# Hybrid decoder layer on eight cores: order of loads, norms and transposes at the start of the first FFN

## The edit

The head takes four chunks instead of three (in all four FFNs). In the first FFN, squares, roots, norms, transposes and copies of a quarter are set by tables among the pairs of the quarter before, two tiles at a time; the transposes of the first norm go to PSUM banks 4 and 5. The queue of SyncE no longer waits for the first up weights before it issues tiles 4 to 7; GpSimd waits for tile 3 before it issues the weights of chunks 1 to 3, and for tile 11 before the down weights. The computation of lambda (VectorE and ScalarE) moves from the first quarter into the first chunks of the body.

```diff
--- before.py
+++ after.py
@@ -25,12 +25,21 @@
 GROUPS = [range(0, 6), range(6, 10), range(10, 16), range(16, 22)]
 NG = len(GROUPS)
 GROUP_OF = [g for g, grp in enumerate(GROUPS) for _ in grp]
-NHEAD = 3
+NHEAD = 4
 NWG = 4
 
 FFN_ORDER = [(c, tq) for tq in range(4) for c in range(NHEAD)] + [(c, tq) for c in range(NHEAD, NCH) for tq in range(4)]
 FFN_POS = {ct: i for i, ct in enumerate(FFN_ORDER)}
 NIT = len(FFN_ORDER)
+SQUARE_AFTER = {(2, 0): (4, 5), (3, 0): (6, 7), (0, 1): (8, 9), (1, 1): (10, 11), (0, 2): (12, 13), (1, 2): (14, 15)}
+ROOT_AFTER = {(2, 0): (4, 2), (3, 0): (6, 2), (1, 1): (8, 4), (1, 2): (12, 4)}
+TURN_AFTER = {(3, 0): (4, 5, 6, 7), (2, 1): (8, 9), (3, 1): (10, 11), (2, 2): (12, 13), (3, 2): (14, 15)}
+NORM_BEFORE = {(3, 0): "n4 n5", (2, 1): "n8 n9", (2, 2): "n12 n13"}
+NORM_AFTER = {(3, 0): "c4 n6 c5 n7 c6 c7", (2, 1): "c8 n10 c9 n11", (3, 1): "c10 c11", (2, 2): "c12 n14 c13 n15",
+              (3, 2): "c14 c15"}
 LAMBDA_INIT = 0.8 - 0.6 * math.exp(-0.3 * 0)
 PI = math.pi
 PIC = 3.1415925
@@ -316,6 +325,10 @@
     pt7 = pb[7].bitcast(BF16)[:, 0:512].rearrange("p (j e) -> p j e", j=4)
     pq = pall[:, 4:7, 0:387].rearrange("p b (s e) -> p b s e", e=129)
 
+    def pt_of(tn, t):
+        return pt[2 if tn == 0 else tn % 3][t % 2]
     def sem(name):
         return es.enter_context(nc.semaphore(name))
 
@@ -397,7 +410,6 @@
         sp_gain(e, 0)
         for t in range(1, 4):
             sp_x(e, 0, t)
-        e.wait_ge(d_wu[0], 16)
         for t in range(4, 8):
             sp_x(e, 0, t)
         for a, b in ((perm, c_perm), (maskb, c_mask.rearrange("p (a b) -> p a b", a=5)), (invf, c_invf)):
@@ -458,11 +470,16 @@
             e.wait_ge(pe_s, end_of(f // 2, 6))
             e.wait_ge(pe_pj, 96 * (f // 2 + 1))
         for c in range(NHEAD):
+            if f == 0 and c == 1:
+                e.wait_ge(d_x[3], 16)
             pool_gate_up(e, f, c)
 
     def pool_ffn_body(e, f):
         if f % 2:
             e.wait_ge(pe_s, end_of(f // 2, 7))
+        if f == 0:
+            e.wait_ge(d_x[11], 16)
         for c in range(NHEAD):
             pool_down(e, f, c)
         for c in range(NHEAD, NCH):
@@ -580,7 +597,7 @@
         elif tn > 0:
             e.wait_ge(act_silu, 2 * (tn // 3) * NIT)
         for dc in range(8):
-            ins = e.transpose(pt[tn % 3][k][:, dc * 128:(dc + 1) * 128], hb[:, k, dc * 128:(dc + 1) * 128], ident[:])
+            ins = e.transpose(pt_of(tn, t)[:, dc * 128:(dc + 1) * 128], hb[:, k, dc * 128:(dc + 1) * 128], ident[:])
         ins.then_inc(pe_tr, 1)
 
     def pe_gate_up(e, f, c, tq):
@@ -616,14 +633,12 @@
                                rhs=wd_r[:, cc % 6, dh * 512:(dh + 1) * 512], start=cc == grp[0], stop=cc == grp[-1])
             ins.then_inc(pe_down, 1)
 
-    def pe_ffn_head(e, f, tn, turned):
-
+    def pe_ffn_head(e, f, tn):
+        if f == 0:
+            for t in range(4):
+                pe_turn(e, tn, t)
         for tq in range(4):
-            for t in range(max(turned, 4 * tq), 4 * tq + 4):
-                if t == 4 * tq and tq > 0:
-
-                    e.wait_ge(act_silu, f * NIT + FFN_POS[NHEAD - 1, tq - 1] + 1)
-                pe_turn(e, tn, t)
             pe_hT_block(e, tn, 4 * tq + 3)
             if f % 2 == 1 and tq == 0:
                 e.wait_ge(dve_o, 32 * (f // 2 + 1))
@@ -632,6 +647,9 @@
                 pe_hT_block(e, tn, NT - 1)
             for c in range(NHEAD):
                 pe_gate_up(e, f, c, tq)
+                if f == 0:
+                    for t in TURN_AFTER.get((c, tq), ()):
+                        pe_turn(e, tn, t)
 
     def pe_ffn_body(e, f):
         for c in range(NHEAD, NCH):
@@ -880,7 +898,7 @@
     def _(e):
         e.wait_ge(dve_init, 1)
         for s in range(NSEQ):
-            pe_ffn_head(e, 2 * s, 3 * s, 0 if s == 0 else NT)
+            pe_ffn_head(e, 2 * s, 3 * s)
             pe_ffn_body(e, 2 * s)
             for b in range(NT + 2):
                 if b < NT:
@@ -893,7 +911,7 @@
                     pe_out_block(e, s, b)
                 if b >= 2:
                     pe_turn(e, 3 * s + 2, b - 2)
-            pe_ffn_head(e, 2 * s + 1, 3 * s + 2, NT)
+            pe_ffn_head(e, 2 * s + 1, 3 * s + 2)
             pe_ffn_body(e, 2 * s + 1)
             for b in range(NT + 2):
                 if b < NT:
@@ -943,7 +961,7 @@
     def act_turn(e, tn, t):
 
         e.wait_ge(pe_tr, tn * 16 + t + 1)
-        e.copy(out=hT[:, :, t * 128:(t + 1) * 128], in_=pt[tn % 3][t % 2].rearrange("p (c t) -> p c t", c=8)).then_inc(act_hT, 1)
+        e.copy(out=hT[:, :, t * 128:(t + 1) * 128], in_=pt_of(tn, t).rearrange("p (c t) -> p c t", c=8)).then_inc(act_hT, 1)
 
 
 
@@ -994,10 +1012,14 @@
             if f % 2 == 1 and i == 0:
                 e.wait_ge(pool_add, 64 * (f // 2 + 1))
             e.activation(out=sg[:, k, :], in_=pb[k], func=AF.Silu).then_inc(act_silu, 1)
-            if f == 0 and c == 0 and tq < 3:
-                for t in range(4 * tq + 4, 4 * tq + 8):
+            if f == 0 and (c, tq) == (NHEAD, 3):
+                e.wait_ge(dve_init, 3)
+                e.activation(out=lams[:, 2:4], in_=lams[:, 0:2], func=AF.Exp).then_inc(act_lam, 1)
+            if f == 0:
+                for t in SQUARE_AFTER.get((c, tq), ()):
                     act_square(e, 0, t)
-                act_root(e, 0, 4 * tq + 4, 4)
+                if (c, tq) in ROOT_AFTER:
+                    act_root(e, 0, *ROOT_AFTER[c, tq])
             if f > 0 and f % 2 == 0 and i < NT:
                 act_final_square(e, f // 2 - 1, i)
                 if i % 4 == 3:
@@ -1079,8 +1101,6 @@
         e.wait_ge(dve_init, 1)
         for t in range(4):
             act_stat(e, 0, t)
-        e.wait_ge(dve_init, 3)
-        e.activation(out=lams[:, 2:4], in_=lams[:, 0:2], func=AF.Exp).then_inc(act_lam, 1)
         for s in range(NSEQ):
             act_ffn(e, 2 * s)
             for b in range(NT + 2):
@@ -1122,7 +1142,7 @@
     def dve_turn(e, tn, t):
         e.wait_ge(pe_tr, tn * 16 + t + 1)
         e.tensor_copy(out=hT[:, :, t * 128:(t + 1) * 128],
-                      in_=pt[tn % 3][t % 2].rearrange("p (c t) -> p c t", c=8)).then_inc(dve_hT, 1)
+                      in_=pt_of(tn, t).rearrange("p (c t) -> p c t", c=8)).then_inc(dve_hT, 1)
 
     def dve_y_block(e, f, g, b):
         if g == 0 and f % 2 == 0:
@@ -1154,17 +1174,23 @@
         e.scalar_tensor_tensor(out=ostage[:, t % 4, :], in0=x_sb[:, t, :], scalar=rstd[:, 1, t:t + 1], in1=gain_f,
                                op0=ALU.mult, op1=ALU.mult).then_inc(dve_fo, 1)
 
-    def dve_ffn_head(e, f, tn, turned):
+    def dve_first_norm(e, steps):
+        for step in steps.split():
+            if step[0] == "n":
+                dve_norm_block(e, 0, int(step[1:]))
+            else:
+                dve_turn(e, 0, int(step[1:]))
+    def dve_ffn_head(e, f):
+        if f == 0:
+            dve_first_norm(e, "n0 n1 c0 n2 c1 n3 c2 c3")
         for tq in range(4):
-            for t in range(max(turned, 4 * tq), 4 * tq + 5):
-                if t < min(NT, 4 * tq + 4):
-                    dve_norm_block(e, tn, t)
-                if t > max(turned, 4 * tq):
-                    dve_turn(e, tn, t - 1)
-            if f == 0 and tq == 0:
-                dve_lambda(e)
             for c in range(NHEAD):
+                if f == 0:
+                    dve_first_norm(e, NORM_BEFORE.get((c, tq), ""))
                 dve_gate(e, f, c, tq)
+                if f == 0:
+                    dve_first_norm(e, NORM_AFTER.get((c, tq), ""))
                 dve_late_final(e, f, c, tq)
 
     def dve_late_final(e, f, c, tq):
@@ -1177,6 +1203,10 @@
         for c in range(NHEAD, NCH):
             for tq in range(4):
                 dve_gate(e, f, c, tq)
+                if f == 0 and (c, tq) == (NHEAD, 0):
+                    dve_lambda(e)
+                if f == 0 and (c, tq) == (NHEAD + 1, 3):
+                    dve_lambda_end(e)
                 dve_late_final(e, f, c, tq)
                 if f % 2 == 0 and 6 <= c < 10:
                     dve_table(e, f // 2, c - 6, tq)
@@ -1385,6 +1415,8 @@
         e.wait_ge(dve_init, 2)
         e.reduce_sum(out=lams[:, 0:1], in_=lamt[:, 0, :], axis=AX.X)
         e.reduce_sum(out=lams[:, 1:2], in_=lamt[:, 2, :], axis=AX.X).then_inc(dve_init, 1)
+    def dve_lambda_end(e):
         e.wait_ge(act_lam, 1)
         e.tensor_tensor(out=lams[:, 0:1], in0=lams[:, 3:4], in1=lams[:, 2:3], op=ALU.subtract).then_inc(dve_init, 1)
         e.wait_ge(dve_init, 4)
@@ -1396,7 +1428,7 @@
         e.memset(onesb[:], 1.0)
         e.memset(epsc[:], EPS).then_inc(dve_init, 1)
         for s in range(NSEQ):
-            dve_ffn_head(e, 2 * s, 3 * s, 0 if s == 0 else NT)
+            dve_ffn_head(e, 2 * s)
             dve_ffn_body(e, 2 * s)
             for b in range(NT + 1):
                 if b < NT:
@@ -1409,7 +1441,7 @@
                     dve_out_block(e, s, b)
                 if b >= 1:
                     dve_norm_block(e, 3 * s + 2, b - 1)
```

(2 more changed lines are left out.)

## What the kernel has to compute

```python
x = x + 0.5 * swiglu(rmsnorm(x, ffn1_norm), ffn1_gate, ffn1_up, ffn1_down)   # 1024 -> 2816 -> 1024
proj = rmsnorm(x, mix_norm) @ w_in
a = diff_attention(...)        # 4 heads, causal; needs lam = exp(lq1.lk1) - exp(lq2.lk2) + lambda_init
b = dilated_attention(...)     # 8 heads, three windows and dilations
x = x + concat(a, b) @ w_out
x = x + 0.5 * swiglu(rmsnorm(x, ffn2_norm), ffn2_gate, ffn2_up, ffn2_down)
return rmsnorm(x, final_norm)

def swiglu(x, w_gate, w_up, w_down): return (silu(x @ w_gate) * (x @ w_up)) @ w_down
def rmsnorm(x, g): return x * rsqrt(mean(x * x) + eps) * g
```

## Baseline

| what | value |
|---|---|
| three timed runs | 3228.95, 3478.16 and 3643.93 us (median 3478.16) |
| the profiled execution | 3228.63 us |
| its span, slowest core | 3227.0 us (all cores 3216.6 to 3227.0) |
| busy share of the span: TensorE, VectorE, ScalarE, GpSimd | 89%, 45%, 35%, 16% |
| chain that ended last: TensorE, VectorE, issue, ScalarE, DMA | 76%, 9%, 7%, 4%, 2% |
| TensorE busy in 0 to 60 us, 60 to 120 us, 120 to 200 us | 18.5, 40.1, 79.6 us |

### Profiler output for the unedited kernel

One profiled execution on the slowest core, in us unless ns is written; L12 is line 12 of the kernel. 1 busy time (PEld: TensorE's weight loads), 2 busy tenths in 40 slices (PEclk: granted clock), 3 DMA queues, 4 the chain that ended last, 5 costly groups with the idle time before them and its releaser, 6 DMA issues.

```text
span 3227.0 us, 53347 instructions; the slowest of 8 cores (3216.6 to 3227.0 us)
## 1 busy us (share of the span) xinstructions
PE 2875.2 (89%) x17906; PEld 1425.9 (44%) x18192; DVE 1460.1 (45%) x2225; ACT 1121.5 (35%) x1766; POOL 503.2 (16%) x576
## 2 busy tenths in 40 slices
PE   4899999888777799999999999988877779999998
PEld 2344444434444444444444444444444444444444
DVE  2345325677444442333254523357764445234235
ACT  3211115455555551110272110355555556301114
POOL 0010010444223000100000100024332220000010
PEclk8899999999988899999999999999999979999999
DMA  6232030101001301321356422100100031112132
GB/s 154 40 55 36 16 53 11 21 13 17 11 11 29 55 27 27 59 40 23 62 150 191 66 40 43 20 11 15 17 11 11 11 53 27 27 29 45 25 53 105
DMA packets 62610, 138.04 MB, mean 43 GB/s; under 512 B 7952, under 2 KB 8080, under 8 KB 62352
## 3 DMA queue, kind: packets, MB, share of 16 engines
q0 software_dynamic: 47232, 86.00, 17.0%
q1 hardware_dynamic: 15120, 48.60, 4.6%
HBM read 203.79 MB, written 16.78 MB: 68 GB/s over the span
## 4 chain that ended last, share of the span: by engine, by line
PE 76%; DVE 9%; issue 7%; ACT 4%; DMA 2%; POOL 1%; DVEq 0%; SPq 0%; ACTq 0%; another core or an unknown queue 0%; POOLq 0%
PE pall L594 18%; PE pall L600 18%; PE pall L615 17%; PE pall L668 7%; PE pall L781 3%; PE pall L830 3%; ACT U L1036 2%; PE pall L709 2%; PE pall L673 2%; DVE U L1241 1%; PE pall L796 1%; PE pall L583 1%; PE pall L724 1%; DVE hb L1119 1%; DVE U L1296 1%
## 5 line engine op out<-in xcount | busy, mean ns | idle before, releaser
L996 ACT ACTIVATE U<-pall 128x512 f32<-128x512 f32 x352 | 209.8, 597 | 1411.3 <-PE pall L594 1405.9
L594 PE MATMUL pall<-hT,U 128*128 128x512 bf16 x2759 | 673.0, 385 | 24.0 <-ACT U L996 13.7
L600 PE MATMUL pall<-hT,U 128*128 128x512 bf16 x2761 | 664.6, 381 | 5.5 <-DVE U L1145 2.6
L1145 DVE TENSOR_TENSOR U<-U,pall 128x512 bf16<-128x512 f32 x352 | 241.9, 688 | 930.2 <-PE pall L600 892.8
L615 PE MATMUL pall<-U 128*128 128x512 bf16 x2752 | 611.8, 379 | 3.4
L1036 ACT ACTIVATE U<-pall 128x1024 bf16<-128x1024 f32 (+1 forms) x472 | 427.6, 934 | 235.3 <-PE pall L709 164.8
L1136 DVE SCALAR_TENSOR_TENSOR x_sb<-pall,x_sb 128x512 f32<-128x512 f32 x512 | 351.9, 691 | 207.5 <-PE pall L615 188.7
L594 PEld LDWEIGHTS pall<-hT,U 128*128 128x128 bf16 x2816 | 277.8, 99 | 360.2 <-issue 36.1
L600 PEld LDWEIGHTS pall<-hT,U 128*128 128x128 bf16 x2816 | 277.0, 98 | 340.3 <-issue 12.4
L615 PEld LDWEIGHTS pall<-U 128*128 128x128 bf16 x2816 | 273.8, 98 | 323.1 <-issue 0.6
L668 PE MATMUL pall<-hT,U 128*128 128x512 bf16 x1200 | 315.0, 407 | 27.5 <-DVE U L1241 10.8
(11 more groups left out here) (90 smaller groups left out, 2054.8 us busy)
## 6 DMA issues: line engine op xcount, KB each, us to landing
U<-ffn_gate POOLq DMA_DIRECT2D x88, 256.0 KB, 6.7
U<-ffn_up POOLq DMA_DIRECT2D x88, 256.0 KB, 7.9
U<-ffn_down POOLq DMA_DIRECT2D x88, 256.0 KB, 8.7
x_sb<-x SPq DMA_DIRECT2D x32, 512.0 KB, 15.2
y<-U SPq DMA_DIRECT2D x32, 512.0 KB, 3.7
U<-w_in POOLq DMA_DIRECT2D x48, 256.0 KB, 3.6
U<-x SPq DMA_DIRECT2D x16, 512.0 KB, 4.6
U<-w_out POOLq DMA_DIRECT2D x16, 256.0 KB, 10.3
```

The costliest lines, as they stand in the source:

```text
L594: ins = e.matmul(pb[k], lhsT=wg_r[:, c % NWG, dc, :], rhs=hT[:, dc, ts], start=dc == 0, stop=dc == 7)
L600: ins = e.matmul(pb[2 + k], lhsT=wu_r[:, c % NWG, dc, :], rhs=hT[:, dc, ts], start=dc == 0, stop=dc == 7)
L996: e.activation(out=sg[:, k, :], in_=pb[k], func=AF.Silu).then_inc(act_silu, 1)
L1145: e.tensor_tensor(out=aT[:, c % 8, tq * 512:(tq + 1) * 512], in0=sg[:, k, :], in1=pb[2 + k], op=ALU.mult).then_inc(dve_aT, 1)
```

## Measured

The edit saved 0.58% of the run time.

Over 20 executions of each kernel, the changed one took 3225.72 us (median; lowest 3191.88) and the one before 3265.32 us (lowest 3224.32). The ratio of the times is 0.9942, with a 95% interval of 0.9914 to 0.9971: faster by 0.6%, some 19 us. The medians also count executions in which a whole die ran at a lower clock; the ratio leaves these out.

A forecast was written before the change was run, and what follows sets the result against it. TensorE bounds the kernel nearly everywhere, but idles about half of its first 120 us. Sixteen pairs end at 107.6 us, 33.5 us earlier, less about 4 us in the third FFN: 3228.6 becomes 3199 us, range 3184 to 3215 us.

The forecast's parts named there:

- TensorE is fed by loads and the first norm in its first 120 us: Kernel start: TensorE, bounding nearly everywhere else, idles about half of its first 120 us, waiting for x and the first norm.
- The first pair starts at 22 us: Start of the first FFN: 22 us instead of 27.63, as fewer weight loads compete with x.
- 12 us of gaps at the quarter borders: First FFN's head: 12 us for gaps at three quarter borders, where last turns and copies ping-pong between TensorE and VectorE.
- 6 us at half rate: First FFN's head: 6 us for matmuls at half rate after idle time, as in the first eight, 3.40 us instead of 1.73.
- 12.2 us for twelve turns: First FFN's head: twelve turns fall among the sixteen pairs, at 1.02 us each, 12.2 us in all.
- The lambda wait: First FFN before the change: the Silu waits for the lambda step, which hangs on a load landing at 46.6 us.
- Chunk 4's ring slot: Third FFN's head: slot free only 10.4 us before use, loads take 12.0 to 13.3 us; costs about 4 us.
- The rival in which these loads take 24.53 us: All FFNs: chunk 4's weights take 24.53 us, four stalls of 14 us, kernel about 3251 us; no separate chance given.
- What the beginning gains reaches the end: Whole kernel: the first head's stretch lies on the path setting the end; 33.5 us gained there, about 4 us given back.
- The start of the sum: Whole kernel: 3228.6 us, the time before the change from which the forecast was reckoned.

## Afterwards

### Why the prediction was wrong in its time though the first FFN went as forecast

The main cause of the measured outcome: the first FFN reached its first down matmuls 29.5 us earlier on average over the cores, and in the first measurement most executions of the changed kernel gave much of it back. In 10 of the 14 that the ratio compares, one or more neighbouring pairs of cores were hit, that is, ended some 20 to 30 us after the others at a lower mean clock. In the one of them that was profiled, six cores ran about 160 us of the second FFN at a granted clock of 0.81 and lost 28 us there; for the other nine the same is inferred from ends and mean clocks. The time is that of the slowest core, so one hit pair is enough. The kernel before lost time so as well: by their times, five of its ten executions below 3260 us. Executions without such a loss took 3225.7 us on average before and 3200.1 us after the change, 25.6 us less. The ratio with all of them was 0.9942; on a chip where the same kernel had no core hit it was 0.9904 (0.9889 to 0.9920), which is 31 us.

- *TensorE is fed by loads and the first norm in its first 120 us.* Right. The sixteen pairs of the first head were forecast to end at 107.6 us instead of 141.1 us; they ended at 110.33 us on the slowest core.
- *The first pair starts at 22 us, since the second tile of x comes sooner.* Off by 2.35 us on the slowest core: it started at 24.35 us, and the wait for the second tile only fell from 7.63 to 6.92 us. With the old order of the loads alone put back, the 24th Silu, just ahead of the down matmuls, ended only 2.2 us later. This term was mis-sized.
- *12 us of gaps at the quarter borders, 6 us at half rate and 12.2 us for twelve turns.* The sum was close, its parts were not, and that was luck. On the slowest core 86.0 us pass from 24.35 to 110.33 us. TensorE is idle for 17.7 us of them, not 12; the twelve turns take 8.0 us, not 12.2, since most of these groups of eight transposes took 0.5 to 0.6 us instead of 1.02. The pairs take 60.9 us, where 55.4 and 6 were forecast; pairs and turns overlap by some 0.5 us.
- *The lambda wait goes.* Right, and worth 10.0 us: with lambda alone put back ahead of the first Silu the third pair waited 10.08 us for it. Spreading the norm among the chunks was worth 11.6 us: with all squares, norms and turns of a quarter put back into one burst TensorE was idle 4.9 us longer on average up to the sixteenth pair, and 7.0 us longer busy with the same matmuls, at a lower clock after longer pauses (granted 0.82 and 0.78 in two stretches where the change had 0.92 and 1.00). With the loads the three parts add up to 23.8 of 29.5 us. The rest, the separate banks and the fourth chunk in the head among it, was not told apart.
- *Chunk 4's ring slot comes free too late in the third FFN and costs 4 us.* Wrong. The forecast took the median landing of all loads in that stretch, 12.0 to 13.3 us; the two loads in question are the first of their burst and landed in 8.6 and 9.6 us, inside the 10.4 us they had. TensorE waited for no load there, and the third FFN took 412.0 us against 412.1 us before. The rival in which these loads take 24.53 us falls with it. That the first FFN won 29.5 us, as much as the forecast had left after this loss, was luck too: it won 30.8 us on the slowest cores where 33.5 were forecast, and the 4 us were not lost.
- *What the beginning gains reaches the end, so 3228.6 us becomes 3199 us.* This is the step that failed. It holds for cores that were not hit: in two later profiles of the same kernel without a hit the cores end at 3187.5 and 3190.2 us on average, against 3220.5 us before, and executions without a hit took 3191.88 to 3205.71 us. It left out that the time is the maximum over eight cores and that the clock of a later, untouched stage need not repeat from one execution to the next. The start of the sum, 3228.6 us, was an execution without a hit, and the range up to 3215 us had no room for a loss of 28 us: the ten executions with a hit took 3220.41 to 3230.49 us.

Two rivals fell. The four-chunk heads of the later FFNs are not to blame: with three-chunk heads there, hit pairs appeared too, in 2 of 4 executions on one chip, and on another not at all. Whether the change makes hits more frequent stays open, as does what brings the clock down. Nor is the loss a wait: the profiled hit core shows TensorE 79.42 us busy of 80, doing 301 matmuls where others do 373.

### What to carry to other kernels

When a gain is visible in one stage and missing in the total, compare the cores and then the same stage on a slow and a fast core: equal busy time with fewer matmuls is a clock, not a wait. To judge whether a ring slot comes free in time, read the landing of that one load, not the median of its neighbours. Work that feeds TensorE from outside is better spread among its matmuls than done in a lump, since a lump costs the pause and then the half-rate matmuls after it.

### What the runs showed of the hardware

The granted clock took a third value. Besides half and full, six of eight cores read 0.81 for about 160 us at the start of the second FFN, and their second FFN took 438.1 us instead of 410 us. By their ends and mean clocks, cores were hit in neighbouring pairs, 19 of 56 pairs in the first measurement; the reading of 0.81 itself is from one trace.

The Trainium skill, in "TensorE: Matmul & The Clock Gate", Part 1 on the clock gate, describes a peak-current limit that takes a whole die to 13/16 of the clock. The size agrees with the 0.81 of this trace; that it is this limit is not shown. The extent does not agree: cores 4 and 5 were hit while cores 6 and 7 of the same die read 1.00, and there the measurement decides. The same note of the Trainium skill advises to budget that clock for sustained dense matmuls on all cores at the default power profile; here core 0 ran from 200 to 400 us in the first FFN, and core 7 from 1160 to 1400 us in the second, at a granted 1.00.
